# Semaphore waits carried by the instructions of the four compute engines

## The diff under test

On TensorE, ScalarE, VectorE and GpSimd a wait is held back until the next instruction. The last wait before an instruction is attached to that instruction; those before it stand as instructions of their own, two semaphores to each. Ahead of a DMA start or a drain all waits stand alone, paired. SyncE stays as it was. Which waits there are, and the order of all other instructions, do not change.

```diff
-    def __init__(self, real):
+    def __init__(self, real, carries=True):
         self.real = real
+        self.carries = carries
         self.had = {}
+        self.ahead = None
+        self.alone = None
 
     def wait_ge(self, sem, value):
         if self.real is None or self.had.get(sem.num, 0) >= value:
             return
         self.had[sem.num] = value
-        self.real.wait_ge(sem, value)
+        if not self.carries:
+            self.real.wait_ge(sem, value)
+            return
+        if self.ahead:
+            self.stand_alone()
+        self.ahead = (sem, value)
+
+    def stand_alone(self):
+        if self.alone is None:
+            self.alone = self.real.wait_ge(*self.ahead)
+        else:
+            self.alone.wait_op(self.ahead[0], self.ahead[1], "sem-ge")
+            self.alone = None
+        self.ahead = None
+
+    def settle(self):
+        if self.ahead:
+            self.stand_alone()
+        self.alone = None
+
+    def carry(self, instruction):
+        if self.ahead:
+            instruction.wait_op(self.ahead[0], self.ahead[1], "sem-ge")
+        self.ahead = self.alone = None
+        return instruction
 
     def matmul(self, out, lhsT, rhs, start=True, stop=True):
-        return self.real.matmul(out, lhsT, rhs, start=start, stop=stop) if self.real else Nothing()
+        return self.carry(self.real.matmul(out, lhsT, rhs, start=start, stop=stop)) if self.real else Nothing()
...
     def dma_start(self, out, in_):
-        return self.real.dma_start(out=out, in_=in_) if self.real else Nothing()
+        if not self.real:
+            return Nothing()
+        self.settle()
+        return self.real.dma_start(out=out, in_=in_)
...
-            block.sync(lambda e: sp_program(Engine(e)))
+            block.sync(lambda e: sp_program(Engine(e, carries=False)))
```

More of the change, by code:

```diff
@@ L74, in wait_ge @@
         self.had[sem.num] = value
-        self.real.wait_ge(sem, value)
+        if not self.carries:
[20 more added lines that the diff above has]
+        return instruction
     def matmul(self, out, lhsT, rhs, start=True, stop=True):
-        return self.real.matmul(out, lhsT, rhs, start=start, stop=stop) if self.real else Nothing()
+        return self.carry(self.real.matmul(out, lhsT, rhs, start=start, stop=stop)) if self.real else Nothing()
     def transpose(self, out, in_, ident):
-        return self.real.transpose(out, in_, ident) if self.real else Nothing()
+        return self.carry(self.real.transpose(out, in_, ident)) if self.real else Nothing()
     def activation(self, out, in_, func, **kw):
-        return self.real.activation(out, in_, func, **kw) if self.real else Nothing()
+        return self.carry(self.real.activation(out, in_, func, **kw)) if self.real else Nothing()
     def copy(self, out, in_):
-        return self.real.copy(out, in_) if self.real else Nothing()
+        return self.carry(self.real.copy(out, in_)) if self.real else Nothing()
     def tensor_copy(self, out, in_):
-        return self.real.tensor_copy(out, in_) if self.real else Nothing()
+        return self.carry(self.real.tensor_copy(out, in_)) if self.real else Nothing()
     def tensor_tensor(self, out, a, b, op):
-        return self.real.tensor_tensor(out, a, b, op) if self.real else Nothing()
+        return self.carry(self.real.tensor_tensor(out, a, b, op)) if self.real else Nothing()
     def tensor_scalar(self, out, a, s1, s2, op0, op1=None):
@@ L98, in tensor_scalar @@
         if op1 is None:
-            return self.real.tensor_scalar(out, a, s1, None, op0)
-        return self.real.tensor_scalar(out, a, s1, s2, op0, op1)
+            return self.carry(self.real.tensor_scalar(out, a, s1, None, op0))
+        return self.carry(self.real.tensor_scalar(out, a, s1, s2, op0, op1))
     def scalar_tensor_tensor(self, out, a, s, b, op0, op1):
-        return self.real.scalar_tensor_tensor(out, a, s, b, op0, op1) if self.real else Nothing()
+        return self.carry(self.real.scalar_tensor_tensor(out, a, s, b, op0, op1)) if self.real else Nothing()
     def tensor_reduce(self, out, in_):
-        return self.real.tensor_reduce(out, in_, mybir.AxisListType.X, ALU.add) if self.real else Nothing()
+        return self.carry(self.real.tensor_reduce(out, in_, mybir.AxisListType.X, ALU.add)) if self.real else Nothing()
     def copy_predicated(self, out, mask, data):
-        return self.real.copy_predicated(out, mask, data) if self.real else Nothing()
+        return self.carry(self.real.copy_predicated(out, mask, data)) if self.real else Nothing()
     def memset(self, out, v):
-        return self.real.memset(out, v) if self.real else Nothing()
+        return self.carry(self.real.memset(out, v)) if self.real else Nothing()
     def dma_start(self, out, in_):
-        return self.real.dma_start(out=out, in_=in_) if self.real else Nothing()
+        if not self.real:
+            return Nothing()
+        self.settle()
+        return self.real.dma_start(out=out, in_=in_)
     def drain(self):
-        return self.real.drain() if self.real else Nothing()
+        if not self.real:
+            return Nothing()
+        self.settle()
+        return self.real.drain()
 def gdn_groups():
```

## The computation

```python
h = modulate(rms_norm(x, g_mix), shift1, scale1)          # adaLN
p = h @ w_in                                              # 1024 -> 4112
o_gdn = delta_rule(fwd) + delta_rule(bwd)                 # 4 heads, conv + l2 norm on q, k
  # S_t = exp(g_t) (I - beta_t k_t k_t^T) S_{t-1} + beta_t k_t v_t^T,  o_t = S_t^T q_t
o_ret = retention(fwd) + retention(bwd)                   # 4 heads, rotary q, k
x = x + gate1 * (concat(norm(o_gdn) * silu(z), norm(o_ret) * silu(rg)) @ w_out)
x = x + gate2 * swiglu(modulate(rms_norm(x, g_ffn), shift2, scale2), w_ffn_in, w_ffn_out)
out = rms_norm(x, final_g)
```

## Where the time went without the edit

| | |
|---|---|
| time, median of 3 runs | 2102.07 us (2098.3 to 2107.63) |
| span of the profiled execution, slowest core | 2098.6 us |
| spans of the 8 cores | 2076.3 to 2098.6 us |
| instructions counted in the span | 44,141 |
| TensorE busy | 1712.9 us (82%), 14,043 matmuls |
| VectorE busy | 1012.3 us (48%), 2,653 instructions |
| ScalarE busy | 877.3 us (42%), 2,265 instructions |
| GpSimd busy | 560.2 us (27%), 766 instructions |
| chain that ended last, by engine | PE 62%, DVE 11%, issue 9%, DMA 7%, ACT 6%, POOL 2% |

### Profiler output for the unedited kernel

One profiled execution on the slowest core, in us unless ns is written; L12 is line 12 of the kernel. 1 busy time (PEld: TensorE's weight loads), 2 busy tenths in 40 slices (PEclk: granted clock), 3 DMA queues, 4 the chain that ended last, 5 costly groups with the idle time before them and its releaser, 6 DMA issues.

```text
span 2098.6 us, 44141 instructions; the slowest of 8 cores (2076.3 to 2098.6 us)
## 1 busy us (share of the span) xinstructions
PE 1712.9 (82%) x14043; PEld 1070.6 (51%) x14174; DVE 1012.3 (48%) x2653; ACT 877.3 (42%) x2265; POOL 560.2 (27%) x766
## 2 busy tenths in 40 slices
PE   6449888887888888888888397597449899999998
PEld 2435456555555556555566286486314444444443
DVE  0532455666566555665556346746644423223212
ACT  2834345555455544554434514615523324233211
POOL 0012233132322422232112256566501102112010
PEclk9559999979999889988999599799769999999999
DMA  8631001000010000002232221100099969879490
GB/s 269 239 43 11 6 2 15 4 7 2 7 12 2 7 2 2 7 15 69 96 100 70 28 38 22 21 2 1 16 235 172 200 136 119 131 117 127 83 141 40
DMA packets 156684, 137.21 MB, mean 65 GB/s; under 512 B 22320, under 2 KB 139824, under 8 KB 156464
## 3 DMA queue, kind: packets, MB, share of 16 engines
q0 software_dynamic: 118816, 55.68, 22.1%
q1 hardware_dynamic: 37648, 78.70, 11.4%
HBM read 181.65 MB, written 8.39 MB: 91 GB/s over the span
## 4 chain that ended last, share of the span: by engine, by line
PE 62%; DVE 11%; issue 9%; DMA 7%; ACT 6%; POOL 2%; SPq 1%; DVEq 1%; ACTq 0%; POOLq 0%
PE bank L78 60%; DMA wst<-w_fi 3%; DMA xt<-xs 2%; PE bank L81 2%; DVE yT L109 2%; ACT Xs L87 2%; DVE Sf L103 2%; SPq L115 1%; ACT L84 1%; DVE Sb L103 1%; POOL ksq L93 1%; ACT yT L87 1%; DVE rts L93 1%; DMA aT<-w_out 1%; DVE rst L106 1%
## 5 line engine op out<-in xcount | busy, mean ns | idle before, releaser
L109 DVE CAST_PREDICATED yT<-lm,bank 128x256 bf16<-128x256 uint8 (+1 forms) x728 | 270.8, 407 | 287.7 <-PE bank L78 208.1
L78 PE MATMUL bank<-yT,wst 128*128 128x512 bf16 x1380 | 311.7, 384 | 13.4 <-DMA wst<-w_fi 9.6
L87 ACT CAST Xs<-bank 128x256 bf16<-128x256 f32 x624 | 210.9, 379 | 112.3 <-PE bank L78 110.5
L78 PEld LDWEIGHTS bank<-yT,wst 128*128 128x128 bf16 x1408 | 138.2, 99 | 180.4 <-issue 21.7
L115 POOL DMA_DIRECT2D wst<-w_fi x88 | 78.0, 893 | 442.1 <-PE bank L78 436.1
L87 ACT CAST yT<-bank 128x256 bf16<-128x256 f32 (+2 forms) x188 | 87.3, 464 | 230.4 <-PE bank L78 228.8
L78 PE MATMUL bank<-hT,wqk 128*128 128x512 bf16 (+2 forms) x719 | 178.8, 378 | 3.0 <-ACT Lrow L87 1.5
L93 POOL TENSOR_TENSOR Ks<-ktg,neG 128x256 bf16<-128x256 bf16 x104 | 63.7, 612 | 414.7 <-DVE ktg L90 403.1
L93 DVE TENSOR_TENSOR aT<-bank,sg 128x512 bf16<-128x512 f32 x88 | 60.8, 691 | 225.2 <-PE bank L78 184.1
L78 PE MATMUL bank<-yT,Mn 128*128 128x128 bf16 x1248 | 152.6, 230 | 19.1 <-DVE yT L109 6.8
L78 PE MATMUL bank<-wfo,aT 128*128 128x512 bf16 x690 | 151.9, 379 | 0.7
(11 more groups left out here) (243 smaller groups left out, 3392.6 us busy)
## 6 DMA issues: line engine op xcount, KB each, us to landing
wst<-w_fi POOLq DMA_DIRECT2D x88, 512.0 KB, 9.3
xt<-xs SPq DMA_DIRECT2D x34, 512.0 KB, 5.6
ob<-w_fo SPq DMA_DIRECT2D x22, 512.0 KB, 8.1
kT<-ada_w SPq DMA_DIRECT2D x8, 1024.0 KB, 5.2
vtok<-ada_w SPq DMA_DIRECT2D x8, 1024.0 KB, 5.3
x<-xo SPq DMA_DIRECT2D x16, 512.0 KB, 9.7
out<-ob SPq DMA_DIRECT2D x16, 512.0 KB, 2.9
adw<-ada_w SPq DMA_DIRECT2D x2, 2048.0 KB, 13.7
```

What stands on the lines that cost most here:

```text
L78: return self.real.matmul(out, lhsT, rhs, start=start, stop=stop) if self.real else Nothing()
L87: return self.real.copy(out, in_) if self.real else Nothing()
L109: return self.real.copy_predicated(out, mask, data) if self.real else Nothing()
```

## Expected

Outside the ends no engine is full; a chain of short instructions handing over between engines sets the time. Gains of 35, 11 and 25 us, taken as 72, bring 2102 to 2030 us, range 1965 to 2085.

## Measured

The kernel now needs 4.2% less time.

The changed kernel takes 2012.96 us (median of 4, 2008.01 to 2022.17), the kernel before 2102.56 us beside it. The ratio is 0.9578, with a 95% interval of 0.955 to 0.9606: about 90 us less.

A forecast was written before the change was run, and what follows sets the result against it.

The forecast's parts named there:

- the mechanism: Between the two ends, a chain of short instructions handing over between engines sets the time, with waits on it as own instructions.
- gates and delta rule: 105 to 1300 us: 1,195 us of work at 3% gives 35 us, from about five of seven waits going in 12 us.
- retention: 270 us, not every stretch so dense, at 4% gives 11 us.
- TensorE's own gaps: Delta rule: one or two gaps of 0.05 us in every 3.5 us, not already in the chain, give 25 us.
- the ends: 0 to 105 us (weights arriving) and 1600 to 2099 us (feed-forward, TensorE busy 479 of 499 us): give nothing.
- the 0.13 us gap: TensorE's 64-column matmuls: next group, behind a wait, starts 0.13 us later, against 0.03 to 0.05 within; about 0.08 us a wait.
- seven waits on the chain: Retention stretch: seven waits take 0.49 of 6.3 us; with carrying and pairing one stays, about 0.4 us, 6%, gone.
- The rival: Carried waits still cost 0.07 us, only paired ones save, slack goes to TensorE's dependent matmuls: about 2095 us; within 0.5%, chance 0.08.
- Table loads: ScalarE's 74 loads of 1.28 us may start ahead of the wait their activation carries: a few us more.

## Looking back

### Why the prediction was right

The forecast was 2030 us (1965 to 2085), the measurement 2013 us, and the mechanism held in its main part.

**The main cause.** A wait that stands as an instruction of its own, between the semaphore's release and the instruction that needs it, delays that instruction by 0.05 to 0.08 us. The delta rule is one long chain of such hand-overs between TensorE, VectorE and ScalarE. Shown by runs: with a long satisfied wait carried and the last one alone, the kernel was back at a ratio of 0.9949 to the kernel before, against 0.9578 for the change. Another 2,733 satisfied waits ahead of TensorE's waits, or 4,228 ahead of the other engines', cost nothing that can be measured (0.9587 and 0.9589). The traces agree: in the median the hand-over from VectorE's masked copy to TensorE's weight load fell from 0.116 to 0.054 us, from VectorE to ScalarE's copy of the retention state from 0.088 to 0.034, and VectorE's to itself from 0.10 to 0.03 us.

**Where.** The forecast was 35 us for gates and delta rule and 11 us for retention, both counted as named waits on the chain, 25 us for TensorE's own gaps and nothing for the ends; these add up to 71 us, not the 72 that it took off. That the ends give nothing was right: the feed-forward took 526.1 us before and 526.6 after. Retention, with the output projection, gave 13. The gate and delta-rule work, with TensorE's gaps, was forecast at 60; its two stretches gave 76 (939.2 to 865.5 and 117.4 to 115.2 us).

**The term that was mis-sized: TensorE.** The prediction gave TensorE's own gaps 25 us. With TensorE alone changed, the kernel was 49 us faster; with the other three alone, 46 us, which is what the prediction had for its chain (35 and 11). That this agrees to the microsecond is in part luck, as the rates of 3% and 4% were read from 12 and 6 us of trace. The count had been taken from the chain of waits, where the rows of VectorE's and ScalarE's waits stand by name. TensorE's waits have none there: its hand-overs are rows of "issue", as one of 0.14 us between VectorE's update of `Sb` and a matmul at 704.49 us. A better estimate was at hand: before, 909 idle stretches ahead of weight loads are put down to "issue", and at the 0.06 us that a hand-over to a weight load lost they make about 56 us. The share of "issue" in the whole chain is no such measure. It fell from 9% to 4% with the change, but is 8% with the satisfied waits added on the three other engines, at the same time as the change.

**The reading of the 0.13 us gap.** The prediction took the 0.13 us between two groups of 64-column matmuls, against 0.03 to 0.05 within a group, as a wait instruction's price of 0.08 us in TensorE's queue. That was a misreading. In the changed kernel, where this wait is carried, the same matmul still starts 0.12 us behind the one before it:

```profile
670.48 0.24 PE L106 MATMUL bank<-Xs,yT 128*128 128x64 bf16 x1
670.60 0.21 PE L106 MATMUL bank<-yT,Xs 128*128 128x64 bf16 x1
```

Over the 309 places of this kind the median distance went from 0.066 to 0.054 us. And 2,733 more satisfied waits on TensorE left the gain as it was (0.9587). So the price of a wait is paid in the hand-over from another engine, not in each place of the queue; that the term of 25 us had the right sign rests in part on luck.

**"The last one is carried" is not "the one that comes last is carried".** The prediction counted that of seven waits on the chain one would stay. In program order the last wait is often the satisfied one: VectorE's 728 masked copies wait for TensorE and then for a value of long ago, so the open wait still stood alone. Swapping these two waits took another 17 us (a ratio of 0.9498 against 0.9578). VectorE's idle time before these copies went from 287.7 to 239.9 us with the change and to 228.1 us with the swap.

**The rival.** The prediction's way to no gain was that a carried wait costs its instruction the same 0.07 us. That was false: with its wait carried, ScalarE's copy of `S0f` starts 0.034 us behind VectorE's update, and 0.088 us with the wait alone.

**Table loads.** The prediction also said that ScalarE's table loads may start ahead of a wait that the activation behind them carries, for a few us more. That they do was right. The idle time before the 74 loads fell from 28.3 to 12.2 us, and in retention one stands where the wait used to be. Before, the load came behind 3.96 us of waiting:

```profile
1282.89 1.28 ACT L84 ACT_TABLE_LOAD   x1 [3.96 <-PE bank L78]
1284.19 0.60 ACT L84 ACTIVATE rzs<-bank 128x512 bf16<-128x512 f32 x1
```

After, it starts at once and the activation waits behind it:

```profile
1206.19 1.28 ACT L112 ACT_TABLE_LOAD   x1
1208.36 0.60 ACT L112 ACTIVATE rzs<-bank 128x512 bf16<-128x512 f32 x1 [0.88 <-PE bank L106]
```

No run measured by itself what that gave the kernel, but the chain leaves it little: the table loads hold 22 us of it before (1.0%), 27 us after (1.3%), and 26 us where a satisfied wait is carried and the loads stand behind an open one again (31.0 us idle before them). So they are no large part of the 90 us.

The Trainium skill, "Perfetto Trace Analysis", sections "Sequencer-only Instruction (DRAIN, etc)" and "DVE / Act Engine Instruction", draws the two cases apart: a compute instruction is decoded and pushed into a wait queue before its semaphores are satisfied, while the sequencer fetches and decodes the next instruction only after one that it handles alone has finished. By that, an instruction behind a wait of its own is decoded only after the release. The 0.05 to 0.08 us saved at each hand-over agree with it; no run here times the decoding itself.

### What to carry to other kernels

Let the instruction carry the wait that is released last in time, not the one that comes last in the program, and put satisfied waits ahead of it, where they cost nothing. To price it, count the hand-overs on the chain at 0.05 to 0.08 us each, and count the idle stretches put down to "issue" before TensorE's weight loads among them. Where an engine is full, as TensorE in the feed-forward here (96% busy), nothing is to be had.

### What the runs showed of the hardware

- With 2,733 more wait instructions on TensorE, or 4,228 more on the other three engines, all long satisfied, the time moved by less than the intervals (0.9587 and 0.9589 against 0.9578), even on the engine that is busy 83% of the span. So they are hidden behind waiting or work.
- Two waits behind each other cost more than the same two in one instruction: VectorE's idle time between two updates of `S0f` was 0.172 and 0.133 us, and 0.104 with the second one carried.
- The granted clock of TensorE rose with the change: the medians of the two dies from 0.905 and 0.906 to 0.914 and 0.912. On core 0, the same core in both profiles, the delta rule went from 942.9 to 865.5 us, its granted clock from 0.91 to 0.94, the time at the lower of the two levels (1.2 GHz) from 165 to 108 us, and TensorE's busy time from 798 to 758 us. With a satisfied wait carried and the open one alone, that core had 142 us at the lower level again, in 930 us. So the clock moved with the waits, and part of their gain may come by way of it; how much was not separated.
- The gains of TensorE's waits (49 us) and of the other engines' (46 us) add up to the whole (89 us) within the intervals: hand-overs in one chain are in series.
